# ScalarE makes the diagonals of V's rows up to two rows ahead of its other work

## What was changed

A constant `AHEAD = 2` is added, and ScalarE's `go` calls a new helper. At place r it issues all diagonals up to row r + 2 that have not been issued yet, but never beyond the step that r belongs to (the coefficients of the next step come from a Gelu that ScalarE itself issues at the last row). The Gelu, the other work and all other engines are as before.

```diff
+AHEAD = 2
...
+            spread_done = [0]
+
+            def spread_to(end):
+
+                for r in range(spread_done[0], end):
+                    spread(r // TOP, r % TOP, r % TOP + 1)
+                spread_done[0] = max(spread_done[0], end)
+
             row = [-ROWS]
 
             def go(end):
                 for r in range(row[0], end):
                     if r >= 0:
-                        spread(r // TOP, r % TOP, r % TOP + 1)
+                        spread_to(min(r + 1 + AHEAD, (r // TOP + 1) * TOP))
                         if r % TOP == TOP - 1 and r < ROWS * T:
                             raise_products(r // TOP + 1)
                     take_to(halves_by(r) // 2)
```

## What the kernel has to compute

```python
a = rmsnorm(h)
q_d, k_d, v_d, q_s, k_s, v_s = a @ w_in                  # 8 heads of 64 each
h += concat(diff_attn(q_d, k_d, v_d), stick_break(q_s, k_s, v_s)) @ w_out
c = rmsnorm(h)
s = product_key_scores(c @ w_query, sub_keys)            # 8 heads, two sides of 128 keys
idx, g = top 16 of the 16 x 16 best sums; g = softmax    # per token and head
act = gelu(c . expert_u[idx])                            # 128 experts a token
h += sum over experts of (g * act) * expert_v[idx]
h += (p @ w_ple) * sigmoid(rmsnorm(h) @ w_pgate)
y = rmsnorm(h)
```

## Baseline

| | us |
|---|---|
| median of three runs | 4168.78 (4160.30 to 4170.25) |
| the profiled execution's own time | 4159.01 |
| its span, first to last instruction | 4157.2 |
| PE / DVE / POOL / ACT busy | 3313.0 / 2908.4 / 2764.6 / 1173.0 |

### Profiler output for the unedited kernel

One profiled execution on the slowest core, in us unless ns is written; L12 is line 12 of the kernel. 1 busy time (PEld: TensorE's weight loads), 2 busy tenths in 40 slices (PEclk: granted clock), 3 DMA queues, 4 the chain that ended last, 5 costly groups with the idle time before them and its releaser, 6 DMA issues.

```text
span 4157.2 us, 32609 instructions
## 1 busy us (share of the span) xinstructions
PE 3313.0 (80%) x9404; PEld 1589.7 (38%) x9404; DVE 2908.4 (70%) x5623; ACT 1173.0 (28%) x2269; POOL 2764.6 (67%) x2355
## 2 busy tenths in 40 slices
PE   7869996778877887887788788868897787758877
PEld 3434443234324333443444244424442342323333
DVE  2276764867787687769776878687768476687775
ACT  2312321143124213421451145115521243111111
POOL 0014545777777777877787777777677566667774
PEclk9989998989999999899999999999999898879998
DMA  5347779899999999999998999999999899899995
GB/s 199 110 138 273 268 266 357 314 377 390 341 364 380 351 358 360 368 342 357 370 352 331 353 374 344 336 351 367 330 362 354 307 354 362 316 330 385 380 387 218
DMA packets 452609, 1369.16 MB, mean 329 GB/s; under 512 B 47697, under 2 KB 118225, under 8 KB 451409
## 3 DMA queue, kind: packets, MB, share of 16 engines
q0 software_dynamic: 331776, 1208.11, 77.7%
q1 hardware_dynamic: 95312, 135.89, 9.2%
q10 hardware_dynamic: 25344, 23.07, 1.6%
HBM read 1338.57 MB, written 28.31 MB: 329 GB/s over the span
## 4 chain that ended last, share of the span: by engine, by line
PE 39%; POOL 22%; DMA 12%; DVE 11%; issue 10%; ACT 5%; ACTq 0%; SPq 0%; POOLq 0%; DVEq 0%
PE sum_ps L844 13%; POOL v_ring L664 11%; POOL u_ring L647 11%; PE z_ps L787 7%; PE z_ps L739 6%; DMA v_ring<-expert_v_in,idx_tile 5%; DMA u_ring<-expert_u_in,idx_tile 4%; DVE u_ring L1570 3%; PE sum_ps L739 3%; PE z_ps L877 2%; DVE arena L1664 1%; DVE neg_max L1766 1%; PE out_ps L904 1%; DMA arena<-g_ffn_in 1%; PE z_ps L1151 1%
## 5 line engine op out<-in xcount | busy, mean ns | idle before, releaser
L844 PE MATMUL sum_ps<-v_ring,diag 128*128 128x512 f32 x3196 | 1701.9, 669 | 602.4 <-DMA v_ring<-expert_v_in,idx_tile 395.9
L647 POOL DMA_INDIRECT u_ring<-expert_u_in,idx_tile x1152 | 1374.1, 1193 | 709.6 <-DVE dots L1570 353.9
L1570 DVE CUSTOM_DVE_ANT_0 u_ring<-u_ring,c_rows 128x1024 f32<-128x1024 f32 x1152 | 1405.7, 1226 | 581.3 <-DMA u_ring<-expert_u_in,idx_tile 568.6
L664 POOL DMA_INDIRECT v_ring<-expert_v_in,idx_tile x1152 | 1340.5, 1164 | 351.2 <-issue 324.3
L844 PEld LDWEIGHTS sum_ps<-v_ring,diag 128*128 128x128 f32 x3196 | 620.8, 209 | 1427.0 <-issue 795.2
L1584 DVE SCALAR_TENSOR_TENSOR acc<-v_ring,coef,acc 128x1024 f32<-128x1024 f32 x344 | 442.5, 1286 | 9.6 <-DMA v_ring<-expert_v_in,idx_tile 9.5
L1227 ACT ACTIVATE diag<-ident,coef 128x128 f32<-128x128 f32 x799 | 288.8, 394 | 526.7 <-PE sum_ps L844 478.8
L787 PE MATMUL z_ps<-weights,arena 128*128 128x512 f32 x768 | 342.5, 599 | 3.9 <-ACT arena L1189 2.2
L739 PE MATMUL z_ps<-weights,arena 128*128 128x512 f32 x576 | 261.5, 605 | 7.3 <-DVE c_rows L1872 3.7
L787 PEld LDWEIGHTS z_ps<-weights,arena 128*128 128x128 f32 x768 | 146.4, 193 | 183.1 <-issue 175.8
L1310 ACT ACTIVATE arena<-z_ps,neg_max 128x128 f32<-128x128 f32 (+7 forms) x128 | 94.7, 740 | 419.3 <-DVE neg_max L1766 419.2
(11 more groups left out here) (192 smaller groups left out, 3029.2 us busy)
## 6 DMA issues: line engine op xcount, KB each, us to landing
u_ring<-expert_u_in,idx_tile POOLq DMA_INDIRECT x1152, 6.4
v_ring<-expert_v_in,idx_tile POOLq DMA_INDIRECT x1152, 6.4
weights<-w_in_in SPq DMA_DIRECT2D x6, 2048.0 KB, 16.6
u_ring<-w_query_in SPq DMA_DIRECT2D x16, 512.0 KB, 4.8
weights<-w_out_in SPq DMA_DIRECT2D x2, 4096.0 KB, 24.5
weights<-w_query_in SPq DMA_DIRECT2D x1, 8192.0 KB, 52.5
qk_turned<-arena ACTq DMA_DIRECT2D x24, 256.0 KB, 6.2
arena<-x_all_in SPq DMA_DIRECT2D x9, 512.0 KB, 7.0
```

What stands on the lines that cost most here:

```text
L647: pool.indirect_dma_start(u_rows[r % U_RING][:, :], None, ins["expert_u"], bass.IndirectOffsetOnAxis(ap=idx_tile[:, e % 2, at:at + 1], axis=0)
L664: pool.indirect_dma_start(v_rows[g % V_RING][:, :], None, ins["expert_v"], bass.IndirectOffsetOnAxis(ap=idx_tile[:, e % 2, at:at + 1], axis=0)
L844: mm = nc.tensor.matmul(sum_ps[:, half * W:(half + 1) * W], diag[:, by_tensor[g] % DIAGS, :], v_rows[g % V_RING][:, half * W:(half + 1) * ...
L1570: nc.vector.tensor_tensor_reduce(row, row, c_rows[e % 2][:, :], 1.0, 0.0, ALU.mult, ALU.add, dots[:, s % 2, r % TOP:r % TOP + 1]).then_inc ...
```

## Timing with the edit

Faster: a run takes 0.93% less time than it did.

The changed kernel took 4118.31 us (median of four runs, 4115.75 to 4127.0); the kernel before took 4164.54 beside it. The ratio is 0.9907, with a 95% interval of 0.9889 to 0.9925. By the medians that is 46 us gained, by the ratio 39 (31 to 46: 4164.54 x 0.0075 to 4164.54 x 0.0111), and the profiled executions differ by 38.9 us of span (4157.2 and 4118.3). The forecast was 21.

A forecast was written before the change was run, and what follows sets the result against it. DMA transfers were taken to bound the long middle, with engines busy 0.96 of the time. Terms 5 + 1 + 14 + 0 + 1 = 21 us came off the 4168.8 us median, giving 4148; range 4114 to 4170.

The forecast's parts named there:

- The samples' stage: From 3230 to 3485 us, fewer TensorE waits for diagonals were to gain 14 us, bounds 3 and 23.
- the stretch that I gave 12 us: From 3255 to 3334 us, DMA share 0.77: TensorE could gain 18.8 us, transfers give 18.2; 12 was taken.
- 1.5 + 0.5: From 3334 to 3449 us, 1.5 of 2.3 us the DMA could give; in the last 36 us, 0.5 of 2.5.
- The query spot: Step 5 of each token block, where queries are projected: one 1.07 us wait per block counts; 5 taken, bounds 0 and 16.6.
- Attending steps: Mostly in the first two middle blocks, DMA share 1.00: 1 us taken, bounds 0 and 14.2; TensorE would await V rows.
- Rows 0: First row of every step: its diagonal stays in place, so 47 waits, 117.5 us, remain.
- The gates' exponents: Two waits behind them, together 14.4 us, the larger 9.26: 0 gained since VectorE is the bound; bounds 0 and 5.4.
- The take-out's delay: In 18 attending steps, up to 3.6 us later behind row 5's diagonal; hidden by ScalarE idling at least 5.63: cost 0.
- the slower rival: ScalarE, held by four diagonals, is late at 18 take-outs, up to 3.6 us each: 4234 us; chance 0.05.
- What would show it: Signs: TensorE's diagonal waits fall from 205 to about 120 us, nearly all at row 0; none over 2 between 3255 and 3465.
- The rival "much more": Whole kernel: transfers go faster once asked earlier, so all 87.8 us of waits come out, 4081 us; chance 0.09.
- 7 forecast (5 + 1 + 0 + 1): Gains outside the samples: query projection 5, attending 1, gates' exponents 0, and 1 for eight other pieces holding 6.6 us.

The follow-up runs named there:

- e1: Kernel before with the look-ahead of two rows in the samples' stage alone: 4130.01 us, ratio 0.9917.
- e2: Kernel before with the look-ahead of two rows everywhere but in the samples' stage: 4150.46 us, ratio 0.9968.
- e6: Kernel before with the look-ahead of two rows only in the attending steps of blocks 1 to 6: 4154.66 us, ratio 0.9994.
- both edits: Look-ahead of two rows plus row 0's diagonal ahead of the first two softmaxes of an attending step: 4091.65 us, ratio 0.9843 to the kernel before.
- e5: Changed kernel with row 0's diagonal also put ahead of the first two softmaxes of an attending step: 4091.65 us, ratio 0.9843 to the kernel before.
- e4: Changed kernel with AHEAD = 3 in place of 2: 4119.57 us, ratio 0.9906 to the kernel before.
- e3: Changed kernel with AHEAD = 1 in place of 2: 4127.43 us, ratio 0.992 to the kernel before.
- e8: Kernel before, no look-ahead, only the samples' second-row diagonal moved ahead of the key copy and log term: 4140.97 us, ratio 0.9956.
- e10: Changed kernel with row 0 first in attending steps and AHEAD = 3 in place of 2: 4086.76 us, ratio 0.9829 to the kernel before.
- e9: Kernel before with row 0's diagonal ahead of the first two softmaxes of an attending step, no look-ahead: 4129.64 us, ratio 0.9922.

## Review

### Why the prediction was right, and where it was not

The direction and the place held: the look-ahead removes the stalls behind ScalarE's other work, and the samples' stage carries it (e1 against e2). The time, 4118.3, lies in the range, near its lower end; the size was about half of the truth.

- **The samples' stage: 14 forecast; 31 measured by the two profiles, 27 by the means of the table, 34 (29 to 41) by e1, all above my bound of 23. This is the step that failed, as a term mis-sized.** In U rows 904 to 927, which hold the stretch that I gave 12 us, 21.8 came (16 by the means). The DMA share of 0.80 left 104.5 x 0.20 = 20.9 us there, so by the two profiles it came out whole, and by the means most of it: my discount ("the pause is shared out rather than gone", since a key copy stays behind the log term) was too large. ScalarE's copy is still behind the log term, but VectorE's wait for the scores shrank by 19.6 us. In U rows 928 to 975, where I allowed 1.5 + 0.5 because a share of 0.98 "has 2.3 us to give" (and the end 2.5), 7.0 came (9 by the means). There the cap itself failed: the same bytes (166.6 us x 366 GB/s = 61.0 MB, 159.6 x 382 = 61.0 MB) moved at a higher rate, with a share that rose from 0.98 to 1.00. The Trainium skill (Perfetto Trace Analysis, Identifying the Most-Contended Engine) says to judge DMA by HBM utilization and not by occupancy, the time that its engines are busy, since with 16 engines occupancy misleads. These windows agree that it misleads: I had read the share as a limit.
- **The query spot: 5 forecast, 0 measured.** The waits did go, and VectorE's wait for scores fell by 1.1 us, as costed. The timeline of TensorE in that step after:

```profile
2260.38 1.95 PE L845 MATMUL sum_ps<-v_ring,diag 128*128 128x512 f32 x4 [1.07 <-ACT diag L1228]
...
2272.09 3.60 PE L845 MATMUL sum_ps<-v_ring,diag 128*128 128x512 f32 x8
...
2300.13 1.98 PE L845 MATMUL sum_ps<-v_ring,diag 128*128 128x512 f32 x4 [1.57 <-DMA v_ring<-expert_v_in,idx_tile]
```

Only row 0 still waits for a diagonal. But the window is 48.40 us as before (step 5 of all six blocks takes 292.8 us before and 293.3 after), and TensorE, early now, waits for its next V row. VectorE's wait in this window, against 7.1 in the earlier trace rows:

```profile
DVE arena L1658 <- ACT arena L1206: 6.0, 2, 5.1
```

Its wait for U rows in the same window went from 8.9 to 9.6 us, so most of the 1.1 us was given back. Here the lower bound was the truth.
- **Attending steps: 1 forecast; 1204.0 and 1205.1 us in the windows, and no gain that e6 could tell.** Right in size. My reason, the DMA share of 1.00 in the first two blocks, was not refuted there, as both edits took no more from these two than 3.7 and 1.2 us. What I did not see is that in the other four blocks stalls do count, those of row 0, which the change leaves.
- **Rows 0.** I left their 117.5 us as they were. They are 139.7 now; 14.4 of the added 22.2 us stand in steps 6 and 7. In step 6 of blocks 1 to 6 TensorE is now early, and ScalarE itself waits 4.5 to 5.3 us for VectorE's coefficients (`weigh`). No loss shows there, but I should have asked what row 0 in attending steps costs: e5 says some 27 us.
- **The gates' exponents: 0 forecast.** TensorE's timeline after, from the row on:

```profile
3642.97 8.38 PE L845 MATMUL sum_ps<-v_ring,diag 128*128 128x512 f32 x12 [5.00 <-DMA v_ring<-expert_v_in,idx_tile]
3652.29 1.98 PE L845 MATMUL sum_ps<-v_ring,diag 128*128 128x512 f32 x4 [0.94 <-DMA v_ring<-expert_v_in,idx_tile]
```

The 9.26 us for the diagonal are gone, and waits for V rows stand in their place. The rest of block 7 took 195.1 us before and 195.6 after (gathers of U rows 976 and 1024), so 0 held.
- **The take-out's delay: 0 forecast, with a cover of 5.63 us.** ScalarE's timeline at the step of the earlier trace rows, from the four diagonals on:

```profile
877.63 1.27 ACT L1228 ACTIVATE diag<-ident,coef 128x128 f32<-128x128 f32 x4
880.16 0.40 ACT L1228 ACTIVATE diag<-ident,coef 128x128 f32<-128x128 f32 x1 [1.26 <-PE sum_ps L845]
881.88 0.40 ACT L1228 ACTIVATE diag<-ident,coef 128x128 f32<-128x128 f32 x1 [1.32 <-PE sum_ps L845]
882.18 0.35 ACT L1343 COPY mix<-out_ps 128x256 f32<-128x256 f32 x1
884.55 0.58 ACT L1319 ACTIVATE arena<-z_ps,neg_max 128x384 f32<-128x384 f32 x1 [2.01 <-DVE neg_max L1775]
```

Two diagonals now hold up the take-out, and the softmax's idle time falls from 5.63 to 2.01 us, by about the 3.6 that I had put on the delay. It is still idle, here and in all 18 steps (1.84 us at the least), so the cover held, and the slower rival had its mechanism but not its condition. With three places (e4) no idle time is left in six of the 18, and the time is the same: even there the rival's price was not paid.
- **What would show it.** Waits for diagonals went to 146.5, not 120, for the grown rows 0. "None over 2 us between 3255 and 3465" was nearly right: two of 3.38 us are left, at row 3 of a step of the samples, one row beyond the look-ahead:

```profile
3339.22 1.96 PE L845 MATMUL sum_ps<-v_ring,diag 128*128 128x512 f32 x4 [3.38 <-ACT diag L1228]
```

- **The rival "much more"** had the mechanism that I thought unlikely (transfers that go faster when asked earlier), though only about half of the 87.8 us came out (31 to 46). Its number, 4081, is near what both edits reach.
- **13 us outside the samples' stage** (e2) against 7 forecast (5 + 1 + 0 + 1): the sum fits roughly, its places do not. They were not found.

### What to carry to other kernels

Follow a stall to the engine that sets the pace before pricing it: here TensorE's waits counted where, as I read the chains, its next product was one that VectorE needs before the dots that POOL's gathers wait for, and counted nothing where TensorE's next need was a V row. In an in-order instruction list, put a short instruction that feeds the busy chain ahead of one that must wait, first rows of a step included; to look ahead only inside a step left some 27 us here. A DMA share near 1 says that packets are in flight, and not that no more bytes can pass: compare GB/s of like stretches. And before you explain a few us between two profiles, look how far a stretch that no edit touches differs between several: here by up to 9 us in 290.

### What the runs showed that I had not expected

- At a DMA share near 1 the rate was not one number: in the late part of the samples' stage 366 to 368 GB/s at a share of 0.97 to 0.98 in the five profiles as it was, 382 to 407 at 1.00 to 1.02 in the seven that have an edit there (the changed kernel, e1, e3, e4, e5, e8, e10), with the same work. Why packets pass quicker when the requests come earlier or more evenly was not tested.
- A pause of TensorE leaves a slow row behind it: in e9 the row behind a pause of 3.01 us took 3.75 us at a granted clock of 0.50, twice the 1.88 of the row ahead of the pause at 1.00. What that adds to the whole time was not shown: in e8 waits of 15.9 us gave 18 (13 to 24).
- Two edits that move the same two rows need not add up in one stage: in the windows of the attending steps the look-ahead alone changed the time by +1.1 us, row 0 first alone by -15.6, both by -36.8. In the whole time they do add up, within the intervals.
